# One expert's loads moved ahead of its ring, and gate matrices loaded whole and split earlier, in a two-layer MoE trunk

### What is the reference?

```python
def hier_moe(x, wg, bg, we, be, w_in, w_out):
    ...
    for g in range(N_EGROUPS):
        h = jnp.einsum('td,edf->tef', xt, w_in_g[g])
        a, b = jnp.split(h, 2, axis=-1)
        h = jax.nn.silu(a) * b * gate[:, g, :, None]
        out = out + jnp.einsum('tef,efd->td', h, w_out_g[g])
    return out.reshape(bsz, seq, dm)
...
        ffn = hier_moe(x, r_wg[i], r_bg[i], r_we[i], r_be[i], e_w_in[i], e_w_out[i])
        x = _layer_norm(ALPHA * x + ffn, ln2_g[i], ln2_b[i])
        x = x + (p[i] @ ple_w[i]) * jax.nn.sigmoid(x @ ple_gw[i] + ple_gb[i])
```

### What was edited?

The aside expert's two loads are issued after the last router product and ahead of the fourth expert's `e_w_out`, and no longer wait for a gather. Both gate halves are loaded whole, directly behind the last expert's loads and ahead of the overflow blocks. Their high parts go to `wb` buffers that experts have left, and both engines split them right after their last block output. The reload of the output rows is issued by SyncE. In the second layer the load of `b_w_uk` waits for the last gate product of the first.

```diff
--- before.py
+++ after.py
@@ -275,8 +275,9 @@
             ("out", 1, 0): halves_of(wb[2][:], wb[3][:]),
             ("out", 1, 1): halves_of(cut(B, 0, 4, BANK), cut(B, 2048, 4, BANK))}
         for l in range(DEPTH):
-            HI["g", l, 0] = halves_of(cut(A, 0, 4, BANK), cut(A, 2048, 4, BANK))
-            HI["g", l, 1] = halves_of(wb[2][:], wb[3][:])
+            for n in range(NB):
+                pair = [wb[(WB_E[l] + STREAMED + 2 * n + r) % RING] for r in range(2)]
+                HI["g", l, n] = halves_of(*(w[:] for w in pair))
         XH = [cut(B, 2048 + 1024 * s, KD, P) for s in range(2)]
 
         PIN, PTT, GBB, PP = cut(C, 0, NT, PLE), cut(C, 1024, 2, T), C[:, 2048:3072], cut(C, 3072, NT, D)
@@ -338,7 +339,6 @@
         lg_ps, lg_read, lg_max, p_exp, p_norm = (sem(n) for n in ("lg_ps", "lg_read", "lg_max", "p_exp", "p_norm"))
         out_done = sem("out_done")
         pe_passed, first_half, last_added = sem("pe_passed"), sem("first_half"), sem("last_added")
-        gw_rest = sem("gw_rest")
         wgt_high, wgt_low, rows_high, rows_low = (sem(n) for n in ("wgt_high", "wgt_low", "rows_high", "rows_low"))
         passed = sem("passed")
 
@@ -449,6 +449,7 @@
                         sp.dma_start(WS, a_w_s[0].rearrange("g t s -> t g s")).then_inc(gm_loaded, 16)
                         sp.dma_start(BS, a_b_s[0].rearrange("g t -> t g"), allow_slow_non_contiguous=True).then_inc(gm_loaded, 16)
                     if l == 1 and n == 1:
+                        sp.wait_ge(job_done, jobs["g", 0, NT - 1, NB - 1].n + 1)
                         load_wb(WB_UK, wbh[WB_UK % RING], b_w_uk[0].rearrange("h (a p) d -> p (h a) d", p=P))
                     if l == 1 and n == 3:
                         load_wb(WB_UV, wbh[WB_UV % RING], b_w_uv[0].rearrange("h (a p) d -> p (h a) d", p=P))
@@ -463,17 +464,18 @@
                     if e < RING - 1:
                         load_wb(WB_E[l] + e, wb[(WB_E[l] + e) % RING][:], e_w_out[l, e].rearrange(ROWS_IN, p=P))
 
-                load_wb(WB_E[l] + RING - 1, wb[(WB_E[l] + RING - 1) % RING][:], e_w_out[l, RING - 1].rearrange(ROWS_IN, p=P))
-
-                sp.wait_ge(xg_full[RING - 1], 16 * (l * NE // RING + 1))
+                sp.wait_ge(job_done, jobs["rt", l, NT - 1].n + 1)
                 sp.dma_start(OWA, e_w_in[l, ASIDE].rearrange(ROWS_IN, p=P)).then_inc(aside_full, 16)
                 sp.dma_start(OWB, e_w_out[l, ASIDE].rearrange(ROWS_IN, p=P)).then_inc(aside_full, 16)
+                load_wb(WB_E[l] + RING - 1, wb[(WB_E[l] + RING - 1) % RING][:], e_w_out[l, RING - 1].rearrange(ROWS_IN, p=P))
                 with sp.Fori(1, NE // RING - 1) as it:
                     load_experts(l, it)
                 for e in range(ASIDE + 1, NE):
                     nb = WB_E[l] + tile_of(e)
                     load_expert(l, e)
                     load_wb(nb, wb[nb % RING][:], e_w_out[l, e].rearrange(ROWS_IN, p=P))
+                for n in range(NB):
+                    load_wa(WA_GW[l] + n, half(ple_gw[l], n))
 
                 sp.wait_ge(units_ready, l + 1)
                 further = sp.value_load(meta[0:1, NOV:NOV + 1], min_val=0, max_val=NOV)
@@ -487,16 +489,10 @@
                             sp.dma_start(OWA, e_w_in[l, bass.ds(e, 1)].rearrange(ROWS_OF_ONE, p=P)).then_inc(ov_w[l], 16)
                             sp.dma_start(OWB, e_w_out[l, bass.ds(e, 1)].rearrange(ROWS_OF_ONE, p=P)).then_inc(ov_w[l], 16)
                         sp.nop()
-                load_wa(WA_GW[l], half(ple_gw[l], 0))
-
-                n = WA_GW[l] + 1
-                slot_free(n - RING, wa_last, wa_used, WA_E)
-                for k in (0, KD // 2):
-                    if k:
-                        sp.wait_ge(rr_full[0], 16 * (l + 1))
-                    sp.dma_start(wa[n % RING][:, k:k + KD // 2, :],
-                                 ple_gw[l][:, BANK:].rearrange(FLAT, p=P)[:, k:k + KD // 2]).then_inc(
-                                     gw_rest if k else wa_full[n % RING], 16)
+                sp.wait_ge(moe_done[l], 1)
+                y_view = y_rows.rearrange("(k t) d -> t k d", k=2)
+                for i in range(NT):
+                    sp.dma_start(RR[l][i], y_view[i * P:(i + 1) * P]).then_inc(rr_full[i], 16)
             for i in range(NT - 1):
 
                 sp.wait_ge(ple_done, NB * (NT + i + 1))
@@ -719,8 +715,6 @@
                         act.wait_ge(first_half, 16)
                     else:
                         act.wait_ge(wa_full[tile_n % RING], wa_turn(tile_n))
-                    if (kind, n) == ("g", 1) and q >= PARTS // 2:
-                        act.wait_ge(gw_rest, 16 * (l + 1))
                     high, values = weight_part(kind, l, n, tile_n, q)
                     s.activation(rounded(high), values, ACT.Copy).then_inc(wgt_high, 1)
 
@@ -862,6 +856,8 @@
                     blocks(it)
                 blocks(NE // RING - 1)
                 halves((l + 1) * NE, 1, RING - 1, 16 * ((l + 1) * NE // RING - 1))
+                for n in range(NB):
+                    weights_high("g", l, n)
 
                 further = act.value_load(meta[0:1, NOV:NOV + 1], min_val=0, max_val=NOV)
                 with act.If(further > 0):
@@ -881,17 +877,8 @@
                                              ACT.Copy).then_inc(ov_e[l], 1)
                         act.nop()
 
-
-                act.wait_ge(moe_done[l], 1)
-                y_view = y_rows.rearrange("(k t) d -> t k d", k=2)
-
-                for i in range(NT):
-                    act.dma_start(RR[l][i], y_view[i * P:(i + 1) * P]).then_inc(rr_full[i], 16)
                 name = "x2a" if l == 0 else "x2b"
-                weights_high("g", l, 0)
-                weights_high("g", l, 1, range(PARTS // 2))
                 turned_high(name, 0, "g")
-                weights_high("g", l, 1, range(PARTS // 2, PARTS))
                 for i in range(NT):
                     for n in range(NB):
                         q = (l * NT + i) * NB + n
@@ -1560,6 +1547,8 @@
                 dve.wait_ge(sc_done[RING - 1], 16 * ((l + 1) * NE // RING - 1))
                 dve.wait_ge(wb_used, (l + 1) * NE)
                 half_out(1, RING - 1).then_inc(yo_v[l], 1)
+                for n in range(NB):
+                    weights_low("g", l, n)
                 further = dve.value_load(meta[0:1, NOV:NOV + 1], min_val=0, max_val=NOV)
                 with dve.If(further > 0):
                     with dve.Fori(0, NOV) as u:
@@ -1582,13 +1571,10 @@
 
                 name = "x2a" if l == 0 else "x2b"
 
-                weights_low("g", l, 0)
                 dve.wait_ge(x_scaled, l + 1)
                 combine(0)
-                weights_low("g", l, 1, range(PARTS // 2))
                 turned_low(name, 0, "g")
                 combine(1)
-                weights_low("g", l, 1, range(PARTS // 2, PARTS))
                 dve.wait_ge(ple_in, 32 * (l + 1))
                 for i in range(NT):
                     for n in range(NB):
```

### What does the profiler show before the change?

One profiled execution on the slowest core, in us unless ns is written; L12 is line 12 of the kernel. 1 busy time (PEld: TensorE's weight loads), 2 busy tenths in 40 slices (PEclk: granted clock), 3 DMA queues, 4 the chain that ended last, 5 costly groups with the idle time before them and its releaser, 6 DMA issues.

```text
span 1234.5 us, 14921 instructions
## 1 busy us (share of the span) xinstructions
PE 1022.8 (83%) x5628; PEld 657.0 (53%) x5628; DVE 438.1 (35%) x819; ACT 303.0 (25%) x553; POOL 244.7 (20%) x356
## 2 busy tenths in 40 slices
PE   5999987997788792889999967698797788779388
PEld 4886873544344451677444455587354444435166
DVE  3358545111101014840099445454421011111474
ACT  3333122221212122210140244411132121212221
POOL 0002121332222211360000000012133222221135
PEclk9999987999989996899999979898799999999689
DMA  9423146999999996083211100004699999999601
GB/s 335 164 103 136 52 166 247 383 379 384 401 396 389 398 396 255 1 264 105 87 49 69 68 1 1 35 18 198 232 389 382 390 395 399 389 388 386 244 8 61
DMA packets 63742, 282.17 MB, mean 229 GB/s; under 512 B 17105, under 2 KB 20305, under 8 KB 47313
## 3 DMA queue, kind: packets, MB, share of 16 engines
q1 hardware_dynamic: 42752, 245.41, 51.6%
q0 software_dynamic: 11392, 21.00, 5.2%
q10 hardware_dynamic: 9552, 15.14, 3.4%
HBM read 275.23 MB, written 23.07 MB: 242 GB/s over the span
## 4 chain that ended last, share of the span: by engine, by line
PE 54%; DMA 28%; DVE 8%; issue 4%; ACT 3%; POOL 1%; SPq 1%; POOLq 0%; DVEq 0%
DMA wa<-in_e_w_in 26%; PE ps L1029 10%; PE ps L1156 9%; PE ps L1043 6%; PE ps L1045 6%; PE ps L1044 6%; PE ps L1170 4%; PE ps L1014 2%; PE ps L988 2%; PE ps L1148 2%; ACT C L782 1%; PE ps L980 1%; PE ps L930 1%; PE ps L956 1%; PE ps L948 1%
## 5 line engine op out<-in xcount | busy, mean ns | idle before, releaser
L1156 PE MATMUL ps<-wa,XT 128*64 128x256 f32 x1984 | 250.1, 409 | 80.3 <-DMA wa<-in_e_w_in 77.9
L1156 PEld LDWEIGHTS ps<-wa,XT 128*64 128x64 f32 x1984 | 153.9, 147 | 197.5 <-issue 144.0
L1527 DVE TENSOR_TENSOR XT<-XT,ps 128x128 f32<-128x128 f32 x64 | 18.5, 288 | 392.3 <-ACT XT L827 392.3
L1170 PE MATMUL ps<-wb,XT 128*64 128x512 f32 x496 | 119.7, 605 | 0.0
L546 POOL TENSOR_SCALAR rstd<-mv 128x1 f32<-128x1 f32 x20 | 26.3, 1314 | 408.2 <-DVE mv L1461 408.2
L823 ACT ACTIVATE XT<-ps 128x256 f32<-128x256 f32 x64 | 24.6, 384 | 292.9 <-PE ps L1156 292.9
L1029 PE MATMUL ps<-XT,wa 128*128 128x512 f32 x208 | 91.6, 601 | 1.3 <-DVE XT L1441 1.1
L1014 PE MATMUL ps<-ident,X 128*128 128x128 f32 x192 | 31.4, 318 | 69.6 <-issue 42.3
L1045 PE MATMUL ps<-wb_r,XT_r 128*128 128x512 f32 x192 | 75.7, 394 | 0.0
L1530 DVE COPY B<-ps 64x512 f32<-64x512 f32 x64 | 44.5, 695 | 76.7 <-PE ps L1170 76.7
L1029 PEld LDWEIGHTS ps<-XT,wa 128*128 128x128 f32 x208 | 39.9, 193 | 51.0 <-issue 49.7
(11 more groups left out here) (213 smaller groups left out, 1544.8 us busy)
## 6 DMA issues: line engine op xcount, KB each, us to landing
wa<-in_e_w_in SPq DMA_DIRECT2D x62, 2048.0 KB, 26.8
wb<-in_e_w_out SPq DMA_DIRECT2D x62, 1024.0 KB, 21.8
wa<-y_rows ACTq DMA_DIRECT2D x8, 1024.0 KB, 8.2
wa<-in_a_w_in SPq DMA_DIRECT2D x3, 2048.0 KB, 13.8
wa<-in_b_w_in SPq DMA_DIRECT2D x3, 2048.0 KB, 8.2
wa<-in_a_w_out SPq DMA_DIRECT2D x2, 2048.0 KB, 7.7
x_rows<-C ACTq DMA_DIRECT2D x8, 512.0 KB, 2.7
A<-in_e_w_in SPq DMA_DIRECT2D x2, 2048.0 KB, 8.7
```

What stands on the lines that cost most here:

```text
L1156: last = mm(ps[n * BLK:(n + 1) * BLK, 2 + k, 0:FF], XGT[k][:, c, :], tile[:, c, n * FF:(n + 1) * FF], start=(c == 0), stop=(c == KD - 1))
L1170: last = mm(ps[n * BLK:(n + 1) * BLK, 4 + 2 * k + n, :], HT[k][:, c, :], tile[:, c, n * BANK:(n + 1) * BANK], start=(c == 0), stop=(c == 1))
```

### How fast was the old version?

| what | value |
|---|---|
| median of 3 runs | 1236.28 us (1235.06 to 1237.07) |
| profiled execution, its own time | 1236.25 us |
| its span in the profile | 1234.5 us |
| mean granted TensorE clock | 0.926 of full speed |
| TensorE busy | 1022.8 us (83%) |
| VectorE, ScalarE, GpSimd busy | 438.1, 303.0, 244.7 us |
| moved by DMA | 282.17 MB, mean 229 GB/s |
| chain that ended last | PE 54%, DMA 28%, DVE 8%, issue 4%, ACT 3% |

### Did it help?

The kernel now needs 0.56% less time.

The changed kernel takes 1229.34 us (median of 5 runs, 1227.11 to 1234.01) against 1236.28 us: a ratio of 0.9944, with a 95% interval of 0.9926 to 0.9961, or 6.9 us less. Its profiled execution took 1228.35 us, with a span of 1226.6 us; the span before was 1234.5 us.

The account below looks back on a forecast made before the run. The weight stream was taken to bound the expert stage, and VectorE's chain (reload, combine, normalize) the stretch after it. (0.5 + 1 + 1.6) x 2 layers = 6 us gave 1230 us, range 1224 to 1236.5.

Parts of the forecast that it names:

- a sum of 3.1 us a layer: Whole forecast per layer: 0.5 us in the front of the expert stage, 1 us and 1.6 us in the back.
- The aside expert's loads give little, since the ring's loads wait for TensorE: Expert stage's start: early 3.1 MB fill a DMA hole; the stream behind gains less than their 8 us, net 0.5 us a layer.
- the 0.5 us a layer: Front of the expert stage: 2.8 us of loads standing over, less 1.5 us regained and a gather 1 us later.
- a start from an empty queue: Weight stream behind the aside loads: starting with nothing queued takes back about 1.5 us of the 2.8 us standing over.
- The first gather meets the end of these loads and lands 1 us later: Expert stage's start: the first gather meets the end of the aside loads and may land 1 us later.
- The first combine starts 1 us earlier: After the expert stage: all eight quarters split at once, so the combine starts near 484.7 instead of 485.66 us: 1 us.
- its 11.1 us: Forecast combine start, counted from the last scatter's issue: VectorE free at about 483.6 us, combine near 484.7 us.
- a branch on the overflow blocks: VectorE's branch between its last split, ending about 483.6 us, and the combine, near 484.7 us.
- The extra megabyte of gate loads fits before the reload: End of the expert stage: the extra 1 MB of gate loads fits before the reload, with no cost counted.
- The split that leaves the path to the third tile gives 1.6 us a layer: Gate product: a 2.36 us VectorE split leaves the path to the third tile, where TensorE idles 2.12 us; 1.6 us counted.
- The later load of the second layer's matrix has room: Second layer: the matrix load that the change moves later has room; no cost counted.
- The strongest way to the other side, a slow gather and scatters slowed by VectorE's splits: Each layer: first gather 2.4 us later, last scatters slowed another 2 us, giving about 1239 us; chance of slower 0.08.

### Why was the prediction right, and where it missed?

The forecast was 1230 us, from a sum of 3.1 us a layer; measured were 1229.34 us. The main cause of the gain is that the reload's four issues left ScalarE, where they had stood ahead of its first weight split: with only these issues moved to SyncE the kernel took 0.9951 of the time before (interval 0.9933 to 0.9969), and the stretch from the issue of the reload to the first combine fell from 7.92 to 5.64 us. In the changed kernel, where the splits are early too, that stretch took 4.94 us in layer 1 and 4.98 us in layer 2, 5.9 us less in both layers together. The reload itself was issued later after the last scatter, which took 3.3 us of that back. The shorter gate product brought another 1.35 us in layer 1 and about 1.3 us in layer 2, and the expert stages 2.2 us, though this last stage varies by over 2 us between executions with the same loads.

- **The aside expert's loads give little, since the ring's loads wait for TensorE.** Right in its mechanism. The ring's next load, which waits until TensorE has used a buffer, was issued 5.3 us after TensorE's first expert product, against 5.5 us in the kernel before, however early the aside loads were. Alone, this part gave a ratio of 0.9978 (0.9963 to 0.9993), about 2.7 us where 1 us in two layers was counted, and in the trace DMA fell to 20 GB/s from 215 to 220 us, the hole that had been from 200 to 207 us. Without this part the changed kernel kept its gain (0.9933, 0.9907 to 0.9958). From first expert product to last scatter the changed kernel needed 1.09 and 1.16 us less than before, but that stretch differs by over 2 us between executions with the same loads (258.2 to 260.5 us in layer 1), so the exact share stays open within about 1 to 4.6 us for both layers. The working behind the 0.5 us a layer was loose: it had 4.7 MB moved between 214.76 and 228.78 us, while the trace has 5.1 MB; it took 1.5 us for a start from an empty queue, while the first packet followed the issue at 214.76 us after 0.95 us; and its own terms leave 0.3 us.
- **The first gather meets the end of these loads and lands 1 us later.** Not borne out. With the aside loads early and nothing else changed it took 8.37 and 8.29 us from its issue to the first expert product, against 8.26 and 8.43 us. In five kernels with early loads it took 8.2 to 8.9 us, apart from the 9.94 us of the changed kernel's second layer, and that has its like, 9.56 us, in a kernel with the loads late.
- **The first combine starts 1 us earlier.** The net was 1.6 us in layer 1 and 1.0 us in layer 2 (12.09 and 11.54 us from the last scatter's issue before, 10.48 and 10.53 us after), but as the difference of two terms that were both missed. One is a gain of 2.98 and 2.90 us from the reload's issue on. The prediction named the reload's issue ahead of the first split and gave its move no term; moving the issues alone gives 2.3 us, and the early splits some 0.7 us more, after which VectorE waits 0.95 and 0.81 us for the landing of the reload. The other is a loss of 1.4 and 1.9 us ahead of it, not all of which reaches the combine. Where the scatter was not delayed (layer 2 of the changed kernel with the aside loads late) the combine followed directly on VectorE's last split, 9.24 us after the scatter's issue. So VectorE's splits do set the start there, as the prediction reckoned, but at 9.24 us and not at its 11.1 us, of which 1.1 us were for a branch on the overflow blocks that cost nothing visible; and the delay cost 1.2 to 1.3 us.
- **The extra megabyte of gate loads fits before the reload.** Wrong in its cost, which was put at nothing. It landed at 474.99 us, ahead of the reload's issue at 476.73, but beside the last scatter, issued at 471.19, and the reload had to wait for that. The reload followed the scatter's issue after 5.54 and 5.55 us instead of 4.17 and 3.66. With no split beside the scatter the 5.5 us stayed (5.56 and 5.44); with the last megabyte loaded late and six of the eight quarters of the gate weights still split early they fell to 4.14 and 3.65. So it is the load, not VectorE's work. What decides is when the load ends: in all six delayed cases of eight traces its last packet started 3.3 us or more after the scatter's issue, and the scatter ended 0.63 us behind it; in the ten others the load had ended within 1.4 us. Two of these ten are with the whole load (3.79 and 3.86 us from scatter to reload), which had landed in time. In layer 2 of the changed kernel, packets of the scatter (0.16 us each) and of the load (0.08 us) start in turn, the scatter's at 1151.27, 1151.50 and 1151.74 us, the load's at 1151.42, 1151.66 and 1151.89 us. The Trainium skill, in "DMA: Bandwidth & Descriptors", section "Queues, rings and completion order", says that each DMA engine takes turns between queues packet by packet. These starts agree with it.
- **The split that leaves the path to the third tile gives 1.6 us a layer.** Right, slightly too large. The gate stage of layer 1 fell from 59.10 to 57.75 us, 1.35 us, and every kernel that splits two quarters after the second combine had 59.08 us or more. TensorE's wait of 2.12 us ahead of the third tile is gone.
- **The later load of the second layer's matrix has room.** Right. `b_w_uk` was issued at 544.30 us instead of 531.12, and the products that read it began only at 679.66 us.
- **The strongest way to the other side, a slow gather and scatters slowed by VectorE's splits.** Only the slow scatter came, from another source, and it cost less than the 2 us feared. With the splits and the issue in their old places, the whole load and the early aside loads together gave 0.9992 (0.9973 to 1.001), so what they cost and what they bring about cancel within that interval.

That the sum fits to within a microsecond is thus in part luck. Without the delay the combine would have come 2.3 to 2.9 us earlier than before, where 1 us was counted, and the delay, counted at nothing, took 1.2 to 1.3 us of it back. What stays open is how much the early splits would bring with ScalarE still issuing the reload; that was not tried.

### What carries over to other kernels?

An engine that both computes and issues transfers can pay for the issues in its own work, here 2.3 us a layer: look for DMA issues directly ahead of the first instruction of a chain, and move them to an engine that has nothing to do there. A load pulled into an idle stretch of DMA gains only as far as the loads behind it can follow; see what each of them waits for before counting bytes. And a load that fits into a gap by its bytes can still hold up a small transfer on the critical path that completes in the same few microseconds; look at when its last packet ends, not only at whether it ends before it is needed.

### What did the runs show of the hardware?

Four issues of 1 MB loads held ScalarE's queue for 2.2 us, and the first activation behind them began within 0.1 us of the last (477.74 plus 2.23, then 480.02). The Trainium skill, in "Trainium Kernel Development and Optimization", section "Key Constraints", says that issuing from several engines only saves issue time, as all queues share the same 16 engines. The landing agrees: the combine started 4.94 us after SyncE's issue, released by the landing of its rows, and in the kernel before, SyncE's wait for the same rows ended by 482.6 us, 4.9 us after ScalarE's. So what moving the issues gained is their time on ScalarE's queue and nothing in the transfer.

The last scatter took 4.42 us on the chain of waits of the changed kernel and 3.04 us before, at a mean DMA rate of only 77 GB/s between 472 and 475 us. The mean busy share of the 16 DMA engines was 0.29 there. A delay from a neighbouring load thus does not show as a busy share of DMA near 1: at the end of the gate load only a few packets were left, and the last rows of the scatter came behind them.
